# Order of the work in a gated linear attention's backward tiles: the next tile's decay sums, exponentials, queries and scores beside the present tile's output

## The diff under test

The order of the calls within each engine's list is changed from the end of `l2b` through the rounds of `l2c`; every call is kept. In a round the sums `C` of tile c-1 now stand before `O` of tile c, and so do `E` before `sqo` and `qe` before `S`. The transposes `T` and the gating `og` of a tile move into the next round, ahead of that round's output. Of the output projections the odd ones move from behind the scores to behind the next round's `O`. The log `sp` of the gate goes to the end of ScalarE's round. At the entry, the gate of step 8 is made within the last iteration of `l2b`, and the gate of step 9, `M(1, 7)` and GpSimd's `kd(1, 8)` come after the first sums or keys. One wait is added to `act_sp`.

```diff
@@ pe_prog
             pe_tr(pe, i)
+            pe_gg(pe, 1, 8) if i == 7 else None
             pe_v(pe, i, 0)
             pe_v(pe, i, 1)
-        pe_gg(pe, 1, 8)
-        pe_M(pe, 0, 7)
-        pe_M(pe, 1, 7)
         pe_R(pe, 1, 8)
         pe_w(pe, 8)
-        pe_gg(pe, 1, 9)
+        pe_M(pe, 0, 7)
         pe.stage('l2c')
         pe_C(pe, 7)
+        pe_gg(pe, 1, 9)
+        pe_M(pe, 1, 7)
         pe_att(pe, 7)
         for j in range(8):
             c, ib = 7 - j, 8 + j
+            pe_C(pe, c - 1) if c else None
+            pe_T(pe, c + 1) if j else None
             pe_O(pe, c)
+            pe_wo2(pe, 2 * (j - 5) + 1, 1, 4) if j >= 5 else None
             pe_M(pe, 1, ib)
-            pe_gg(pe, 1, ib + 2) if ib < 14 else None
-            pe_C(pe, c - 1) if c else None
             if ib < 15:
                 pe_R(pe, 1, ib + 1)
                 pe_w(pe, ib + 1)
+            pe_gg(pe, 1, ib + 2) if ib < 14 else None
+            pe_att(pe, c - 1) if c else None
             pe_wo2(pe, 2 * (j - 4), 1, 4) if j >= 4 else None
-            pe_att(pe, c - 1) if c else None
-            pe_wo2(pe, 2 * (j - 4) + 1, 1, 4) if j >= 4 else None
-            pe_T(pe, c)
+        pe_T(pe, 0)
+        pe_wo2(pe, 7, 1, 4)
@@ act_sp
             if i >= 10:
                 act.wait_ge('pe', 'C', 1, 17 - i)
-            elif i >= 2:
+            if i >= 2:
                 act.wait_ge('pe', 'w', i - 2)
@@ act_prog
+            if i == 7:
+                act_gate2(act, 1, 8)
+                act_sp(act, 1, 8)
             act_v2(act, i)
-        act_gate2(act, 1, 8)
-        act_sp(act, 1, 8)
         act_kdx(act, 1, 8)
         act_wl(act, 1, 8)
-        act_gate2(act, 1, 9)
-        act_sp(act, 1, 9)
         act.stage('l2c')
         act_E(act, 0, 7)
         act_E(act, 1, 7)
+        act_gate2(act, 1, 9)
+        act_sp(act, 1, 9)
         act_sbs(act, 1, 8)
         for j in range(8):
             c, ib = 7 - j, 8 + j
-            act_sqo(act, c)
             if c:
                 act_E(act, 0, c - 1)
                 act_E(act, 1, c - 1)
+            act_sqo(act, c)
+            if ib < 15:
+                act_kdx(act, 1, ib + 1)
+                act_wl(act, 1, ib + 1)
+            act_gate2(act, 1, ib + 2) if ib < 14 else None
+            act_sbs(act, 1, ib + 1) if ib < 15 else None
             act_rso(act, c)
             act_on(act, c, 0)
             act_on(act, c, 1)
-            if ib < 14:
-                act_gate2(act, 1, ib + 2)
-                act_sp(act, 1, ib + 2)
-            if ib < 15:
-                act_kdx(act, 1, ib + 1)
-                act_wl(act, 1, ib + 1)
-                act_sbs(act, 1, ib + 1)
+            act_sp(act, 1, ib + 2) if ib < 14 else None
@@ dve_prog
         dve_S(dve, 0, 7)
-        dve_S(dve, 1, 7)
         dve.stage('l2c')
         dve_qe(dve, 0, 7)
+        dve_S(dve, 1, 7)
         dve_qe(dve, 1, 7)
         dve_am(dve, 0, 7)
         dve_am(dve, 1, 7)
         for j in range(8):
             c, ib = 7 - j, 8 + j
+            if j:
+                dve_og(dve, c + 1, 0)
+                dve_og(dve, c + 1, 1)
+            if c:
+                dve_qe(dve, 0, c - 1)
+                dve_qe(dve, 1, c - 1)
+            dve_x3(dve, 2 * (j - 5) + 1, 1, 4) if j >= 5 else None
             dve_S(dve, 1, ib)
             dve_red(dve, c)
             if c:
-                dve_qe(dve, 0, c - 1)
-                dve_qe(dve, 1, c - 1)
+                dve_am(dve, 0, c - 1)
+                dve_am(dve, 1, c - 1)
             dve_on(dve, c, 2)
             dve_on(dve, c, 3)
             dve_x3(dve, 2 * (j - 4), 1, 4) if j >= 4 else None
-            if c:
-                dve_am(dve, 0, c - 1)
-                dve_am(dve, 1, c - 1)
-            dve_x3(dve, 2 * (j - 4) + 1, 1, 4) if j >= 4 else None
-            dve_og(dve, c, 0)
-            dve_og(dve, c, 1)
+        dve_og(dve, 0, 0)
+        dve_og(dve, 0, 1)
+        dve_x3(dve, 7, 1, 4)
@@ pool_prog
-        pool_kd(pool, 1, 8)
         pool.stage('l2c')
         pool_ke(pool, 0, 7)
         pool_ke(pool, 1, 7)
+        pool_kd(pool, 1, 8)
```

## What the kernel has to compute

```python
def _gla_chunk_scan(q, k, v, g, s0):
    ...
    def step(s, inp):
        q_c, k_c, v_c, g_c = inp
        bc = jnp.cumsum(g_c, axis=-2)
        b_last = bc[..., -1:, :]
        qe = q_c * jnp.exp(bc)
        ke = k_c * jnp.exp(-bc)
        att = jnp.where(mask, jnp.einsum('zbhid,zbhjd->zbhij', qe, ke), 0.0)
        o = jnp.einsum('zbhij,zbhje->zbhie', att, v_c) + jnp.einsum('zbhid,zbhde->zbhie', qe, s)
        s = (jnp.exp(b_last)[..., 0, :, None] * s
             + jnp.einsum('zbhjd,zbhje->zbhde', k_c * jnp.exp(b_last - bc), v_c))
        return s, o
...
def _mixer_gla(h, s0, w_in, w_out, gk1, gk2, gk_b, g_norm):
    ...
    o = _unorient(o)
    o = o * lax.rsqrt(jnp.mean(o * o, axis=-1, keepdims=True) + NORM_EPS) * g_norm
    o = o.reshape(b, t, GLA_DV_TOTAL) * jax.nn.silu(zg.astype(f32))
    return o.astype(h.dtype) @ w_out, s_fin
```

## Where the time went without the edit

| what | value |
|---|---|
| median of 3 runs | 1979.87 us (1978.09 to 1981.83) |
| profiled execution, its own time | 1986.0 us |
| its span, slowest core | 1984.5 us (the eight: 1963.8 to 1984.5) |
| busy, share of the span: TensorE | 1651.5 us, 83% |
| VectorE | 1217.9 us, 61% |
| ScalarE | 1034.4 us, 52% |
| GpSimd | 918.7 us, 46% |
| chain that ended last, TensorE's share | 66% |

### Profiler output for the unedited kernel

How to read it: one execution, slowest core, us unless ns; L and a number is a source line. 1 busy time by engine, 2 the same in 40 slices (tenths; PEclk the granted TensorE clock), 3 DMA queues, 4 the chain that set the end, 5 groups by cost and what they waited for, 6 DMA issues and landing times.

```text
span 1984.5 us, 76923 instructions; the slowest of 8 cores (1963.8 to 1984.5 us)
## 1 busy us (share of the span) xinstructions
PE 1651.5 (83%) x32128; PEld 1038.8 (52%) x32224; DVE 1217.9 (61%) x2152; ACT 1034.4 (52%) x1948; POOL 918.7 (46%) x1096
## 2 busy tenths in 40 slices
PE   0479999988899998899889899989887678999556
PEld 0234444435676666666666666667665333444432
DVE  0566664424556788766798667886776534334665
ACT  1432222055656687656777566876555424355552
POOL 1253333325555676656677556766663342112230
PEclk9989999988999999999999999999988789999678
DMA  9626552700100200100100102000002532101202
GB/s 250 192 53 160 128 96 54 196 15 2 30 7 9 33 9 6 31 11 20 22 7 15 26 9 33 9 6 17 11 31 72 94 106 43 22 33 34 53 22 96
DMA packets 46989, 102.30 MB, mean 52 GB/s; under 512 B 4340, under 2 KB 18036, under 8 KB 44728
## 3 DMA queue, kind: packets, MB, share of 16 engines
q1 hardware_dynamic: 29064, 66.37, 10.5%
q0 software_dynamic: 17584, 31.00, 10.3%
HBM read 107.39 MB, written 20.97 MB: 65 GB/s over the span
## 4 chain that ended last, share of the span: by engine, by line
PE 66%; issue 10%; ACT 9%; DVE 8%; DMA 3%; POOL 2%; SPq 0%; DVEq 0%; ACTq 0%; POOLq 0%
PE ps L305 66%; DVE E L322 3%; DMA E<-ada 3%; ACT E L309 2%; POOL E L319 2%; ACT G L1141 1%; ACT G L1139 1%; DVE G L322 1%; DVE E L319 1%; ACT E L310 1%; ACT E L1960 1%; DVE OB L322 0%; ACT L1181 0%; DVE HT L313 0%; DVE RSO L2269 0%
## 5 line engine op out<-in xcount | busy, mean ns | idle before, releaser
L305 PE MATMUL ps<-E 64*64 64x64 bf16 (+1 forms) x17532 | 505.8, 200 | 85.6 <-issue 41.5
L305 PEld LDWEIGHTS ps<-E 64*64 64x64 bf16 x17532 | 427.0, 112 | 191.0 <-issue 173.2
L309 ACT ACTIVATE E<-ps 128x512 bf16<-128x512 f32 (+2 forms) x680 | 353.3, 561 | 230.9 <-PE ps L305 230.6
L305 PE MATMUL ps<-HT,E 128*128 128x512 bf16 (+1 forms) x1284 | 287.4, 383 | 25.9 <-ACT E L309 13.2
L322 DVE SCALAR_TENSOR_TENSOR E<-E,ps 128x512 bf16<-128x512 bf16 x320 | 217.0, 684 | 146.2 <-PE ps L305 144.6
L305 PE MATMUL ps<-G,E 64*64 64x64 bf16 (+2 forms) x3516 | 219.8, 204 | 18.6 <-issue 11.8
L305 PEld LDWEIGHTS ps<-HT,E 128*128 128x128 bf16 (+1 forms) x1312 | 128.8, 99 | 182.4 <-issue 33.1
L305 PE MATMUL ps<-HT,G 128*128 128x512 bf16 x795 | 211.2, 396 | 14.7 <-DVE OB L322 8.3
L305 PEld LDWEIGHTS ps<-G,E 64*64 64x64 bf16 (+1 forms) x3516 | 167.7, 111 | 46.1 <-issue 38.5
L319 POOL TENSOR_TENSOR T<-T,G 128x512 f32<-128x512 f32 x64 | 74.0, 1156 | 242.0 <-DVE LBS L1398 107.2
L319 DVE TENSOR_TENSOR E<-ps,CB 128x512 bf16<-128x512 f32 x272 | 174.4, 683 | 10.0 <-PE ps L305 9.3
(11 more groups left out here) (191 smaller groups left out, 2887.6 us busy)
## 6 DMA issues: line engine op xcount, KB each, us to landing
E<-ada SPq DMA_DIRECT2D x48, 512.0 KB, 6.3
G<-xT SPq DMA_DIRECT2D x8, 1024.0 KB, 22.3
E<-ewt POOLq DMA_DIRECT2D x32, 256.0 KB, 10.8
x<-G SPq DMA_DIRECT2D x32, 256.0 KB, 3.0
G<-ewt POOLq DMA_DIRECT2D x32, 256.0 KB, 5.0
o_wkv<-E SPq DMA_DIRECT2D x32, 128.0 KB, 2.0
G<-x SPq DMA_DIRECT2D x4, 1024.0 KB, 8.6
E<-owin POOLq DMA_DIRECT2D x2, 2048.0 KB, 13.9
```

The source lines that it names most:

```text
L305: return pe.h.matmul(out, lhsT, rhs, start=start, stop=stop, **open_)
L309: return act.h.activation(out=out, in_=in_, func=ACT.Copy)
```

## Measured

Change in run time: -1.6%.

| what | before | after |
|---|---|---|
| median | 1980.85 us (4 runs) | 1950.97 us (4 runs) |
| ratio, with 95% interval | | 0.9839 [0.9801, 0.9877] |
| profiled execution, its own time | 1986.0 us | 1949.83 us |
| its span, slowest core | 1984.5 us | 1948.3 us |

Some executions, 2042.6 us among the four before, fell in a slower state in which part of the chip's cores showed a lower clock, so that ratios, and the times of the experiments, are those of the other executions alone.

A forecast was written before the change was run, and what follows sets the result against it. In the second layer's backward pass no engine is full and a ring of waits sets the rounds. Plain rounds 5, product rounds 6, entry 3 and transposes 1 sum to 15 us of 1980: 1965 us, range 1955 to 1977.

The forecast's parts named there:

- The ring: Chain of waits through the engines in the second layer's backward rounds: new length 11.5 us at low clock, some 9.6 high.
- The first term: Plain rounds: exponentials and query products run while TensorE computes the output; 1.2 us from each of four, 5 us.
- The second term: Rounds with output products: one product in the ring, one filling the normalisation wait; 1.7 us from three or four, 6 us.
- Entry and end: Entry to the rounds: first sums and keys go first, 3 us; end: shorter last transposes, 1 us.
- The way to the other side: Rounds: late gate log, sums and transposes before outputs, product in ring cost 1 us net each; 1988 us; slower 0.09.

## Review

### Why the forecast had the direction and missed the size

The forecast was 1965 us, a gain of 15, with a range of 1955 to 1977. The kernel took 1950.97 us, a gain of 29 to 30, and below the range. The traces of the same core before and after put 30.2 us of gain into the last 142 us, where the changed rounds lie.

In what follows a round is the stretch from one of VectorE's sums of squares (`red`) to the next. The first four are plain; the next three have two output products (`wo2`) each, a product being eight matmuls of 128x512. The ring is the chain of waits through the engines that sets a round's length.

**What made the gain.** The main cause is that the output products stopped lengthening that ring. Over the three rounds with two products each, the kernel went from 47.8 to 30.7 us, 17.1 of the 30.2. The same rounds without any product took 33.8 us in the old order and 30.0 in the new. So the products cost 14.0 us before and 0.7 us after; that is 13.3 of the 17.1, and 3.8 is the shorter round itself.

**Why they cost 14.0 us.** The first product of each pair stood in TensorE's list behind the column sums (`w`) and their exponential, for which TensorE waited 4.7 to 5.2 us because they came late in ScalarE's list, and ahead of the scores that the next output needs. The second stood ahead of the transposes, which that output follows in the list. So ScalarE's list and TensorE's products came one after the other. With the column sums and their two exponentials moved ahead of the rest of ScalarE's list, and nothing else, the three rounds fell from 47.8 to 39.9 us, and plain rounds hardly (0.8 us in four): about half of the price was the waiting line in front of the products. In the complete new order, with the products put back in their old places, and the masked scores on VectorE behind the normalisation again as before, the three rounds took 34.9 us and the stretch behind them 27.7 in place of 23.5: the products' own places, with that piece of VectorE's order, give another 4.2 us in the rounds and 4.2 behind them, and the kernel took 1958.25 us. The rest of the price went with parts of the new order that no run tried alone.

**The first term, plain rounds: right, slightly small.** Forecast were 1.2 us in each of four, 5 us; measured were 6.0 in all. The ring was worked out as 9.6 us at TensorE's high clock and 11.5 at the low one; the rounds took 10.2 to 10.6 at a granted clock of 0.84. Its parts come from more than the exponentials that the forecast named: with the exponentials and queries alone ahead of the output, the four rounds gained 2.4 us, and with the column sums alone ahead, 0.8.

**The second term, rounds with products: this step failed.** It said that one of the two products now stands in the ring and the other fills the wait for normalisation, and took 1.7 us from each of three or four rounds, 6 us. Three rounds gave 17.1. Two things in it were wrong. The product between output and state product costs the ring little: VectorE makes queries until 1886.3 us of the trace, so a product of 1.89 us fits beneath them, and only VectorE's addition of 0.75 us for it comes between the queries and the additions to the state at 1887.11. And the price in the old order was never read: a plain round of 10.9 to 13.0 us beside product rounds of 14.7 to 17.0 us was there in the trace, and a round whose products become free can fall to the plain round's length. Plain rounds of the new order, estimated at 9.6 to 11.5 us, would have given three product rounds of at most 35 us and with them 13 us or more of gain.

**The clock: part of the price, not the cause.** In the product rounds the granted clock rose from 0.79 to 1.00, and that looks like a rival. The rows of the kernel before bound it:

```profile
1901.86 3.57 PE L305 MATMUL ps<-HT 128*128 128x512 bf16 x8 [0.96 <-ACT WL L2061]
1905.22 1.06 PE L305 MATMUL ps<-E 128*128 128x128 bf16 x8
...
1906.43 1.92 PE L305 MATMUL ps<-HT 128*128 128x512 bf16 x8 [0.15 <-DVE G L322]
...
1908.86 0.49 PE L305 MATMUL ps<-G,E 128*128 128x256 bf16 x3
```

In its three product rounds the first product of each pair, behind a wait, took 3.57 us, the second ones 1.92, 2.45 and 1.89; the scores behind the first took 1.06, 1.06 and 0.80. At the granted clock of 1.00 a product takes 1.89 us and these scores 0.61. The output's matmuls already ran as fast as in the kernel after, 0.49 us for three of 256 columns. So a full clock would have saved an estimated 6.7 us in the three rounds, 5.6 of it in the products, and some 10 of the 17.1 us at the least are the order's. Nor did a lower clock make rounds long: in the new order they take 30.0 us at 0.83, without products, and 30.7 us at 1.00, with them. In the old order with nine extra 128x512 matmuls a round, the mean clock rose to 0.82 to 0.89 and the product rounds gained 0.2 to 2.1 us; this says little, as the first product still took 3.07 us. At the full clock the final products, which follow each other without a wait, come 1.73 us apart:

```profile
1917.77 0.75 DVE L322 SCALAR_TENSOR_TENSOR G<-ps,MOD,G 128x512 f32<-128x512 f32 x1 [0.98 <-PE ps L305]
1919.50 0.75 DVE L322 SCALAR_TENSOR_TENSOR G<-ps,MOD,G 128x512 f32<-128x512 f32 x1 [0.97 <-PE ps L305]
```

These are VectorE's additions in the kernel after, one for each product of eight matmuls, and 1.73 us over eight is 216 ns. The Trainium skill's page "TensorE: Matmul & The Clock Gate", section "Wait — 56ns, not 53.3ns?", gives 215.7 ns from start to start for 512 columns at the warm clock; the trace agrees. At 1.73 us each, six products are 10.4 us of TensorE's time, beside a measured price of 14.0. The old order at a clock of 1.00 was not reached in a run, so how the 17.1 us splits between order and clock stays open within that bound.

**Entry and end: right sign, small numbers.** Forecast were 3 us at the entry, with the first sums and keys ahead of the gate's work, and 1 us from shorter last transposes; measured were 4.9 and 2.2. Counted from VectorE's last copy of a value tile, the first exponentials came 8.7 us later before and 3.4 after, the first scores 11.7 and 6.9. At the end it was not the transposes' own length: they took 0.61 us both before and after. A product of 3.19 us stood ahead of them before and stands behind them now, so that they started 6.7 us after the last sum of squares before and 3.1 after. Without products in the rounds the stretch behind them is 35.5 us in the old order and 36.0 in the new.

**The way to the other side: seen, but outweighed.** It said that ScalarE's log of the gate, last in its round, would hold the next decay sums. It does: TensorE waits 1.7 us there in a plain round and 1.35 in a product round. With two other waits, 1.4 us for the masked scores and 1.1 for the column sums' exponential, TensorE now waits 4.2 us in a plain round, where before it waited 4.7 to 4.9 us ahead of the column sums and 0.5 ahead of the output.

### What to carry to other kernels

When work of one engine stands in its list behind something that another engine frees late, the work and that engine's list add up; read the price of such work by comparing rounds with and without it in the trace before, and ask what a round would cost if it became free. A product is hidden not where its own engine idles but where the ring runs through another engine: here beneath VectorE's queries and beneath ScalarE's normalisation. Parts of a reordering do not add: moving the next tile's sums, exponentials and queries ahead, alone, gave a loss of 1.4 us (2.4 gained in plain rounds, 3.8 lost in product rounds), and moving the column sums ahead, alone, a gain of 8.7, where the whole gives 23.1 in the same seven rounds, of which 4.2 are the products' places.

### What the runs showed of the hardware

The same product of eight 128x512 matmuls took 3.57 us behind a wait of about 5 us and 1.89 us a few microseconds later in the same round: these are TensorE's two clock levels, 1.2 and 2.4 GHz. Extra matmuls did not hold the high level as expected: in the old order with nine more 128x512 matmuls a round, TensorE was busy 36.2 of 49.9 us in the plain rounds, and the granted clock was 0.76, while the kernel before had 0.71 with 25.9 us busy. A mean over a round hides which matmuls had the high level: with 0.76 in the plain rounds, the output's ran at the low one, 0.85 us for three of 256 columns, against 0.49 in the product rounds. In the new order it was 0.84 in the plain rounds with 24.4 of 41.5 us busy (0.80 to 0.84 over the cores), and 1.00 in the product rounds with 24.1 of 30.7, on each of the eight cores.
